# Two-layer trunk with routed experts: split-precision products regrouped, pooling by band matrices, routing folds batched

### Which function is being tuned?

```python
def multiscale_pool(a, w_pool, scale):     # windows 2, 4, 8, 16, one for each of 4 groups
    ...
    pooled = ((cs[:, 1:] - lo_sum) / count - af).astype(a.dtype)
    y = jnp.einsum('bsgc,gcd->bsgd', pooled, w_pool) * scale

def even_mixer(h, ...):
    z = h @ w_in
    a, cq, ckv, kr = jnp.split(z, ...)
    pool = multiscale_pool(a.reshape(b, s, POOL_GROUPS, POOL_CH), pool_w, pool_scale)
    ...                                    # attention on q, k, v from the latents
    return jnp.concatenate([pool, att], axis=-1) @ w_out

def moe_swiglu(h, router, w_gate, w_up, w_down):
    t = h.reshape(b * s, d)
    logits = (t @ router).astype(jnp.float32)
    top_val, top_idx = lax.top_k(logits, TOP_K)
    ...
    for e in range(N_EXPERTS):
        out = out + gates[:, e:e + 1] * swiglu(t, w_gate[e], w_up[e], w_down[e])

# x = x + even_mixer(rms_norm(x)); x = x + swiglu(rms_norm(x))
# x = x + odd_mixer(rms_norm(x));  x = x + moe_swiglu(rms_norm(x)); return rms_norm(x)
```

### What was edited?

- Every projection waits for the high part of its unit first and does all high x high products of the unit, then waits for the low part and does high x low, then low x high. Waits for the low part of the activations move behind as well (`xe_lo`, `ht_lo`, `hid_lo`, `mix_lo`, `hT_lo`). The unit that ends the last round keeps its old order.
- The first 512 columns of layer 0's input projection are computed with tokens on the partitions (two units of 4 slices x 512 columns, before two of 8 x 256 by features). Their pooling is 12 products with band matrices that arrive by DMA. The four shifted additions on GpSimd and the scaling on VectorE go; PSUM is copied out by both engines. The products with `pool_w` move from ahead of the scores to between the two groups of scores. A copy of the key's rotary part goes from VectorE to ScalarE.
- The norm weights are applied in every round as the turned rows leave PSUM, on ScalarE and VectorE, eight instructions each on 128x128 in place of two each on 128x512. The rows stored in HBM are x times 1/rms only, made by ScalarE; `g_row` and its DMA go.
- The tables of the further rounds are folded for all three at once, ahead of the first round's later work. The rows of y are zeroed in layer 0's SwiGLU stage.

```diff
-                pe.wait_ge(lo_ready, n + 1)
+                pe.wait_ge(hi_ready, n + 1)
...
 def project(bank, n):
     for half in range(2):
         hi, lo = unit(n + half)
         if n == 0:
+            pe.wait_ge(xe_hi_ready, rnd * 2 + (half + 1))
+        for k in range(4):
+            mm(bank[:, :], xe_hi[:, 4 * half + k, :], hi[:, k * 512:(k + 1) * 512], start=half + k == 0, stop=False)
+        low_of(n + half)
+        for k in range(4):
+            mm(bank[:, :], xe_hi[:, 4 * half + k, :], lo[:, k * 512:(k + 1) * 512], start=False, stop=False)
+        if n == 0:
             pe.wait_ge(xe_ready, rnd * 2 + (half + 1))
         for k in range(4):
-            kk = 4 * half + k
-            last = product(bank[:, :], (xe_hi[:, kk, :], xe_lo[:, kk, :]), ...)
+            last = mm(bank[:, :], xe_lo[:, 4 * half + k, :], hi[:, k * 512:(k + 1) * 512], start=False, stop=4 * half + k == KD - 1)
         last.then_inc(multiplied, 1)
...
 # pooling, TensorE
+            pe.wait_ge(bands_in, 16)
             for g in range(POOL_G):
-                last = mm(B[6 + g // 2][...], pw[:, g, :], pooled[:, g, :], start=True, stop=True)
+                mm(out[:, at0:mid], a_in[:, 0, ch], bands[:, g, 0:P], start=True, stop=True)
+                mm(out[:, mid:mid + P], a_in[:, 1, ch], bands[:, g, P + PAD:BAND], start=True, stop=False)
+                last = mm(out[:, mid:mid + PAD], a_in[:, 0, ch], bands[:, g, P:P + PAD], start=False, stop=True)
...
 # GpSimd
-            for j in range(MORE):
-                mask = mj[:, j, :].unsqueeze(1).broadcast_to([P, TC, NE])
-                chain(pool.tensor_tensor(fold[:, :, :], mask, slot_of[...], ALU.mult))
-                fold_into(slot_of[:, NE + j, :], fold)
-                chain(pool.tensor_tensor(fold[:, :, :], mask, row_of[...], ALU.mult))
-                fold_into(row_of[:, NE + j, :], fold)
-                chain(pool.tensor_tensor(fold[:, 0:1, :], mj[:, j:j + 1, :], C("eidx").unsqueeze(1), ALU.mult))
-                fold_into(info_f[:, 1 + j:2 + j], fold[:, 0:1, :])
+            for table in (slot_of, row_of):
+                chain(pool.tensor_tensor(fold[:, :, :, :], mask, entries, ALU.mult))
+                for w in (4, 2):
+                    chain(pool.tensor_tensor(fold[:, :, :, 0:w], fold[:, :, :, 0:w], fold[:, :, :, w:2 * w], ALU.add))
+                chain(pool.tensor_tensor(table[:, NE:NE + MORE, :], fold[:, :, :, 0], fold[:, :, :, 1], ALU.add))
...
 # ScalarE, each round; VectorE likewise for xe_lo
-                    A(xe_hi[:, 4 * b:4 * b + 4, :], B[4 + b][:, :].rearrange("p (k s) -> p k s", k=4), ACT.Copy)
+                    for k in range(4 * b, 4 * b + 4):
+                        last = A(xe_hi[:, k, :], B[4 + b][:, ...], ACT.Copy, scale=PR("g_ffn1")[:, k:k + 1])
...
+            for c in range(TC):
+                A(xn[:, c, :], x[:, c, :], ACT.Copy, scale=rstd[:, 3, c:c + 1]).then_inc(hg_ready, 1)
 # VectorE
-            dve.wait_ge(g_row_in, 16)
-                    V.scalar_tensor_tensor(xn[:, c, cols], x[:, c, cols], rstd[:, 3, c:c + 1], g_row[:, cols], ALU.mult, ALU.mult)
```

More of the change, by code:

```diff
@@ L35 @@
 PAD = 16
+BAND = 2 * P + PAD
 A_W = 512
@@ L99, in homes @@
 def homes():
-    out = [u % 2 for u in range(U_OUT0)] + [1, 0, HOME_E, 1]
+    out = [0, 1, 0, 1, HOME_M] + [0, 1, HOME_E, 1]
     for i in range(U_ODD0 + 8 - U_EVEN):
@@ L137, in HT_AT, with pool_bands @@
     return 6 * j + 7 if j < JB - 1 else U_EXP - 2
+def pool_bands():
+    t = np.arange(SEQ)
+    out = np.zeros((P, POOL_G, BAND), np.float32)
+    for g, width in enumerate(POOL_W):
+        inside = (t[:, None] <= t[None, :]) & (t[:, None] > t[None, :] - width)
+        band = inside / np.minimum(t + 1, width)[None, :] - np.eye(SEQ)
+        out[:, g, 0:P + PAD] = band[0:P, 0:P + PAD]
+        out[:, g, P + PAD:] = band[P:, P:]
+    return out
 def constants():
@@ L404, in build @@
             dense_units.append(rows_of(w_in0, sum(LAT_PARTS[:part]) * P, nk, A_W, A_W + LAT))
-        for c in range(2):
-            dense_units.append(rows_of(w_in0, 0, KD, c * 256, c * 256 + 256))
+        for half in range(2):
+            dense_units.append(rows_of(w_in0, half * 512, 4, 0, A_W))
         for c in range(4):
@@ L538, in _ @@
             pool.memset(kr96[:, :, 0:NOPE], 0.0).then_inc(kr96_zeroed, 1)
[L539 to L551, removed]
+            pool.memset(zero[:, :], 0.0).then_inc(zero_ready, 1)
             pool.wait_ge(params_in, 16)
@@ L556, in _ @@
             pool.tensor_tensor(wsT, wsT, C("causal").unsqueeze(1).broadcast_to([P, POOL_G, P]), ALU.mult).then_inc(wsT_ready, 1)
+            pool.wait_ge(multiplied, U_EVEN + 12)
+            pool.wait_ge(zero_ready, 1)
+            for c in range(4):
+                pool.dma_start(y_rows[c * P:(c + 1) * P, :], zero[:, :]).then_inc(y_zeroed, 16)
             pool.wait_ge(x_ready, 8)
@@ L642, in take @@
                 unit_no[0] += 1
-                pe.wait_ge(lo_ready, n + 1)
[L644 to L650, removed]
+                pe.wait_ge(hi_ready, n + 1)
+                return [v.rearrange("p (k n) -> p k n", k=k) for v in (hi_of(n, k * w), lo_of(n, k * w))] + [n + 1]
             def transpose_x(layer, c, b):
@@ L668, in spread_rstd, with tokens_major @@
                 last.then_inc(row_made, 1)
-            def tokens_major(layer, banks, width, parts, turn=False):
+            def tokens_major(layer, banks, width, parts, k_from=0, turn=False):
                 for part, nk in enumerate(parts):
-                    w = take(nk, width)
+                    w_hi, w_lo, lo_at = take(nk, width)
+                    k0 = k_from + sum(parts[:part])
                     for c in range(TC):
+                        out, cols, done = banks[c][:, 0:width], slice(c * P, (c + 1) * P), TC * KD * layer + KD * c + k0
@@ L675, in tokens_major @@
                         for k in range(nk):
[L676 to L681, removed]
+                            pe.wait_ge(hT_act, done + k + 1)
@@ new lines, in tokens_major @@
+                            mm(out, hT_hi[:, k0 + k, cols], w_hi[:, k, :], start=k0 + k == 0, stop=False)
+                        if turn and part == 0 and c == 0:
+                            transpose_x(layer, 1, 0)
+                        pe.wait_ge(lo_ready, lo_at)
+                        for k in range(nk):
+                            mm(out, hT_hi[:, k0 + k, cols], w_lo[:, k, :], start=False, stop=False)
+                        if turn and part == 0 and c == 0:
+                            transpose_x(layer, 1, 1)
@@ L682, in tokens_major @@
+                        for k in range(nk):
+                            pe.wait_ge(hT_dve, done + k + 1)
+                            last = mm(out, hT_lo[:, k0 + k, cols], w_hi[:, k, :], start=False, stop=k0 + k == KD - 1)
                     last.then_inc(multiplied, 1)
             def features_major(layer, bank):
-                w = take(KD, 256)
+                w_hi, w_lo, lo_at = take(KD, 256)
                 for m in range(2):
+                    out, cols, done = bank[:, m * SEQ:(m + 1) * SEQ], slice(m * P, (m + 1) * P), TC * KD * layer + KD
@@ L688, in features_major @@
                     for k in range(KD):
-                        pe.wait_ge(hT_dve, TC * KD * layer + KD + k + 1)
-                        last = product(bank[:, m * SEQ:(m + 1) * SEQ], [v[:, k, m * P:(m + 1) * P] for v in w], [h[:, k, :] for h in (hT_hi, hT_lo)],
-                                       k == 0, k == KD - 1)
+                        pe.wait_ge(hT_act, done + k + 1)
+                        mm(out, w_hi[:, k, cols], hT_hi[:, k, :], start=k == 0, stop=False)
+                    pe.wait_ge(lo_ready, lo_at)
@@ L692, in features_major, with to_width @@
+                    for k in range(KD):
+                        mm(out, w_lo[:, k, cols], hT_hi[:, k, :], start=False, stop=False)
+                    for k in range(KD):
+                        pe.wait_ge(hT_dve, done + k + 1)
+                        last = mm(out, w_hi[:, k, cols], hT_lo[:, k, :], start=False, stop=k == KD - 1)
                 last.then_inc(multiplied, 1)
-            def to_width(w, c, chunk_of, first, last, turn=None):
+            def to_width(w, c, chunk_of, low, first, last, turn=None):
+                w_hi, w_lo, lo_at = w
+                outs = [B[2 * c + half][:, :] for half in range(2)]
+                cols = [slice(half * 512, (half + 1) * 512) for half in range(2)]
@@ L696, in to_width @@
                 for k in range(2):
                     for half in range(2):
[L698 to L701, removed]
-                return ins
-            def back_to_width(n, chunk_of):
+                        mm(outs[half], chunk_of(k, c)[0], w_hi[:, k, cols[half]], start=first and k == 0, stop=False)
@@ new lines, in to_width @@
+                if turn is not None:
+                    transpose_x(turn, 0, 0)
+                pe.wait_ge(lo_ready, lo_at)
+                for k in range(2):
```

(112 more changed lines are left out.)

195 lines of the change are left out of this document (92 added, 103 removed).

### What did one profiled run look like?

One profiled execution on the slowest core, in us unless ns is written; L12 is line 12 of the kernel. 1 busy time (PEld: TensorE's weight loads), 2 busy tenths in 40 slices (PEclk: granted clock), 3 DMA queues, 4 the chain that ended last, 5 costly groups with the idle time before them and its releaser, 6 DMA issues.

```text
span 1381.9 us, 18577 instructions
## 1 busy us (share of the span) xinstructions
PE 1338.9 (97%) x6834; PEld 1133.4 (82%) x6834; DVE 1096.5 (79%) x856; ACT 915.4 (66%) x792; POOL 86.6 (6%) x95
## 2 busy tenths in 40 slices
PE   6899999999989999999999999999999999999997
PEld 6679999979877788888888888888888888888886
DVE  4756555566559788888898888898889889888897
ACT  6355444464566677777777777777777777777775
POOL 0200000000107300000000000000000000000000
PEclk9999999999999999999999999999999999999999
DMA  9325755544079999999999999999999999999992
GB/s 354 118 92 199 245 190 191 176 138 151 18 263 341 399 389 370 380 382 377 390 381 386 358 390 386 360 387 363 397 366 381 385 370 388 376 386 372 395 395 101
DMA packets 194474, 431.33 MB, mean 312 GB/s; under 512 B 7040, under 2 KB 38912, under 8 KB 194304
## 3 DMA queue, kind: packets, MB, share of 16 engines
q1 hardware_dynamic: 190864, 417.65, 82.3%
q0 software_dynamic: 3568, 13.11, 2.4%
HBM read 422.34 MB, written 8.39 MB: 312 GB/s over the span
## 4 chain that ended last, share of the span: by engine, by line
PE 88%; DVE 4%; ACT 3%; POOL 2%; issue 1%; DMA 0%; SPq 0%; DVEq 0%; ACTq 0%; POOLq 0%
PE bank L648 28%; PE bank L650 28%; PE bank L649 28%; PE bank L991 2%; DVE dw_lo L1301 1%; PE bank L752 1%; POOL fold L594 1%; DVE wlo L1670 1%; DVE wlo L1298 0%; ACT dw_hi L1052 0%; DMA x<-in_x 0%; ACT S L1103 0%; PE bank L934 0%; POOL fold L595 0%; PE bank L659 0%
## 5 line engine op out<-in xcount | busy, mean ns | idle before, releaser
L1670 DVE TENSOR_TENSOR wlo<-raw,whi 128x2048 fp32r<-128x2048 f32 x286 | 653.1, 2291 | 93.6 <-ACT whi L1246 92.6
L1246 ACT ACTIVATE whi<-raw 128x2048 fp32r<-128x2048 f32 x286 | 547.7, 1918 | 150.7 <-PE bank L650 150.7
L648 PE MATMUL bank<-whi,xe_hi 128*128 128x512 f32 x896 | 354.5, 396 | 3.4 <-DVE wlo L1670 1.7
L650 PE MATMUL bank<-whi,xe_lo 128*128 128x512 f32 x896 | 349.5, 390 | 0.0
L649 PE MATMUL bank<-wlo,xe_hi 128*128 128x512 f32 x896 | 349.0, 389 | 0.0
L648 PEld LDWEIGHTS bank<-whi,xe_hi 128*128 128x128 f32 x896 | 168.3, 188 | 40.1 <-DVE wlo L1670 5.2
L650 PEld LDWEIGHTS bank<-whi,xe_lo 128*128 128x128 f32 x896 | 168.2, 188 | 35.9
L649 PEld LDWEIGHTS bank<-wlo,xe_hi 128*128 128x128 f32 x896 | 168.4, 188 | 33.3
L648 PE MATMUL bank<-whi,ht_hi 128*128 128x512 f32 x448 | 177.6, 397 | 2.9 <-DVE wlo L1670 2.8
L649 PE MATMUL bank<-wlo,ht_hi 128*128 128x512 f32 x448 | 175.1, 391 | 0.0
L650 PE MATMUL bank<-whi,ht_lo 128*128 128x512 f32 x448 | 175.0, 391 | 0.0
(11 more groups left out here) (313 smaller groups left out, 1388.5 us busy)
## 6 DMA issues: line engine op xcount, KB each, us to landing
raw<-in_od_moe_w_up SPq DMA_DIRECT2D x104, 1024.0 KB, 7.7
raw<-in_od_moe_w_down SPq DMA_DIRECT2D x96, 1024.0 KB, 7.1
raw<-in_od_moe_w_gate SPq DMA_DIRECT2D x88, 1024.0 KB, 7.5
raw_more<-in_od_moe_w_gate SPq DMA_DIRECT2D x24, 1024.0 KB, 7.1
raw_more<-in_od_moe_w_down SPq DMA_DIRECT2D x16, 1024.0 KB, 7.7
raw<-in_ev_ffn_w_gate SPq DMA_DIRECT2D x11, 1024.0 KB, 5.2
raw<-in_ev_ffn_w_up SPq DMA_DIRECT2D x11, 1024.0 KB, 5.5
raw<-in_ev_ffn_w_down SPq DMA_DIRECT2D x11, 1024.0 KB, 4.9
```

The costliest lines, as they stand in the source:

```text
L648: mm(out, a[0], b[0], start=first, stop=False)
L650: return mm(out, a[1], b[0], start=False, stop=last)
L1246: A(whi[:, n % SPLIT, :], raw_of(U_DENSE + n), ACT.Copy).then_inc(hi_ready, 1)
L1670: V.tensor_tensor(wlo[:, n % SPLIT, :], raw_of(U_DENSE + n), whi[:, n % SPLIT, :].bitcast(F32), ALU.subtract).then_inc(lo_ready, 1)
```

### How fast was the old version?

| what | value |
|---|---|
| time, median of 3 runs (lowest to highest) | 1389.49 us (1384.20 to 1392.36) |
| the profiled execution's own time | 1383.93 us |
| its span | 1381.9 us |
| mean granted clock of TensorE | 0.994 |
| TensorE (PE) busy | 1338.9 us, 97% |
| VectorE (DVE) busy | 1096.5 us, 79% |
| ScalarE (ACT) busy | 915.4 us, 66% |
| GpSimd (POOL) busy | 86.6 us, 6% |
| moved by DMA | 431.33 MB, mean 312 GB/s |

### Faster or slower?

Run time went down by 1.5%.

| | before | after |
|---|---|---|
| time, median (lowest to highest) of 4 runs | 1386.98 us (1384.20 to 1392.36) | 1367.02 us (1364.14 to 1369.43) |
| ratio, 95% interval | | 0.9851 (0.9811 to 0.9890) |
| span of the profiled execution | 1381.9 us | 1365.1 us |

The kernel is 20 us faster by the medians and 16.8 us by the two spans. The rest lies between executions: the profiled execution of before (1383.93 us) was one of its fastest.

The account below looks back on a forecast made before the run. TensorE was taken to bound the kernel, gaining only where it stands still. Experts' start 8 us, dense layers 4 and pooling 2 sum to 14 us, giving 1375.5 us, range 1366 to 1385.

Parts of the forecast that it names:

- Folds: At the experts' start, near 450 us: half as many folds, begun some 10 us earlier, end VectorE's wait; 4.3 us, clock included.
- the stored rows: At the experts' start: VectorE's 2.65 us on these rows goes to ScalarE, ending a TensorE wait for weights; 2 us.
- the tokens: At the experts' start: TensorE's 1.7 us wait for the low part of the gathered tokens; 1.5 us gained.
- filled waits: In the dense layers: high x high products fill most of TensorE's 5.9 us of waits for weights' low parts; some 4 us.
- the pooling: Ahead of the pooling product: TensorE's 2.2 us wait shrinks with VectorE relieved of windows and a copy; 2 us.
- Experts' rounds: In the experts' undisturbed window TensorE is busy all 40 us and no matmul goes, so no gain there; 0 us.
- The extra instructions of each round fit into VectorE's slack: In the experts' rounds: VectorE, busy 35.16 us of 40, has room for the added instructions.
- The way to slower, later issue of every matmul: Remaining 930 us: new order delays some 4,300 matmuls, 5 ns each, costing 21 us, giving 1396 us; chance of slower 0.06.

### Why the prediction held in time and direction, and which of its terms were off

The forecast was 1375.5 us (1366 to 1385), 14 us below the earlier median of 1389.49; measured were 1367.02 us, with 1386.98 for the kernel before. The direction and the bound (TensorE, which can gain only where it stands still) were right. The sum was too small (14 us for 16.8 in the spans and 20 in the medians), the time lies 1 us inside the lower end of the range, two terms were mis-sized and one was missing.

- **Main cause.** TensorE hardly stands waiting for VectorE's low parts any more (12.1 us before for those of weights and gathered tokens, 3.4 after), because all high x high products of a unit come first and the wait stands behind them. With only those waits moved back in front, and everything else as changed, the kernel took 1384.31 us; with the old order of the products as well, 1383.44 us, a ratio of 0.9990 (0.9966 to 1.0014) to the kernel before. Without this part the medians show no gain; runs at the same mean clock of 0.994 leave some 3 us (1380.8 us against 1383.9 to 1384.3). Not all of the 17 us that came back are the waits themselves: with the waits in front and the norm weights left out of the second and later rounds the kernel took 1377.12 us, 10.1 us over the changed one.
- **Folds, forecast 4.3 us: right.** VectorE waited 3.59 us for GpSimd's folds (the sums that make the tables of further rounds), and TensorE lost 4.5 us in one step near 450 us, half clock included. In the kernel before with nothing but the folds of all further rounds batched, that step was gone, at a ratio of 0.9972 (0.9949 to 0.9995). The forecast gave fewer folds and an earlier start together as the reason; each alone is enough. Unbatched folds with the early start took 1366.10 us.
- **First expert's start, forecast 2 us for the stored rows and 1.5 for the tokens: 2.5 measured.** From the router's first product to the first expert's it was 15.42 us and is 13.56: the wait for the tokens' low part (1.65 us) is gone, as forecast. Only 0.6 us more were gained by the second transposition of hidden values. The stored rows are the term that fell short: the wait for a weight's low part some 10 us behind the first product was 1.71 us and is still 1.14, though VectorE no longer makes those rows: ahead of that low part it now stands 0.96 us for ScalarE's high part.
- **Dense layers, forecast 4 us for filled waits and 2 for the pooling: 6.9 us in the spans**, and 9.6 in another profiled execution whose kernel is the same up to there, in which one stretch of half clock did not occur. The part mis-sized is the pooling, forecast at 2 us: with the old pooling and its input projection the kernel took 1372.97 us, its span 5.8 us longer, of which, by an estimate from the stages, some 3.5 us are there at full clock; the rest goes with stretches of half clock. The count had taken the wait for `vv` only. It had left out what lies ahead of it: the query up-projection starts at 33.26 us with the new form and at 37.63 with the old one put back, where TensorE waits 0.4 + 1.1 us in the second by-feature unit and 1.0 for the turned latents, spreads 1/rms (0.6), and does the projection in 96 matmuls of 256 columns (11.5 us) and not in 48 of 512 (10.9).
- **Experts' rounds, forecast 0 us: 2.9 measured.** The forecast read the experts as undisturbed, from a window of 40 us (520 to 560) in which TensorE shows as busy throughout. That window holds a round end, and in it a weight load that waited 0.37 us for a low part (at 543.24 us), which TensorE's busy time does not show. Such a wait stood behind each round's turned rows and stands nowhere in the rounds now; a round took 119.01 us and takes 118.78. From the turning of the last round's rows to the end it was 142.3 us and is 140.9. This is the term that was missing altogether.
- **"The extra instructions of each round fit into VectorE's slack": true here, and not for the reason given.** A mean of 35.16 us busy of 40 does not show slack at the point of the round's end where they stand. With the waits in front a round took 119.70 us, and with the norm weights left out of the later rounds 119.03: the instructions cost 0.67 us a round, 4.7 us in seven. The late waits hide them.
- **The way to slower, later issue of every matmul: did not occur.** Six units of 12 matmuls take 16.79 us in both orders.

Why the parts do not add up: the old folds cost 4.5 us, the old pooling 3.5 to 5.8, and weights applied in every round 4.7 where the waits stand in front. With the low parts waited for first, most of what the new folds and pooling gain is met by the weights' cost and by new waits for low parts; the kernel with the waits moved back in front lists 3.4 + 1.8 us of them for weights of the dense layers. That VectorE's low parts then follow as the limit is read from these waits; no run isolates it. How the 6.9 us of the dense layers split between late waits and pooling is not settled closer than the 3 us that one stretch of half clock moves.

### What carries over to other kernels?

Where an operand is split into a high and a low part by two engines in turn, do all products of the high part first and wait for the low part as late as the accumulation allows: here it cost no matmul, took away most of the waits, and hid small additions to the engine that makes the low parts. Read the slack of an engine at the point where the new work stands (here the round's end), not as a mean over a longer window, and look for waits of the weight loads too: a matmul engine that shows as busy throughout can still hide some. A helper's chain that ends just after its consumer asks needs only an earlier start or fewer steps; find when the consumer asks before doing both. Before a difference of a few us between two profiles is put down to a change, compare the granted clock of the stretches in both.

### What did the runs show of the hardware?

GpSimd's small products and additions (128x1 to 128x16) take 0.19 to 0.23 us, or 1.6 to 2.3 us when they fall into one of VectorE's subtractions of two 128x2048 tiles in SBUF (2.29 us each). In the chain before, ten of the 36 fold steps were long ones, and the chain lasted 30 us. The Trainium skill, SBUF — State Buffer, section "SBUF: two separate sides", says that the ports that VectorE and GpSimd share are "an exclusive lock, not a bandwidth split", also for VectorE operations with two SBUF inputs. The trace agrees: the subtractions keep their 2.29 us and the small step ends with them.

The granted clock of TensorE was 0.57 in the window from 70 to 78 us of the kernel after, so mostly the lower of its two levels (1.2 GHz), and 1.00 in the same window of the changed kernel with its folds made one by one, after the same waits of TensorE (0.8, 0.8, 0.2 and 0.7 us between 40 and 70 us). The Trainium skill, TensorE: Matmul & The Clock Gate, section "What's actually happening", tells of a gate between full and half rate set by how busy the array has been. The traces agree in so far as the fall stands right behind waits, and show that a kernel that is the same up to there can escape it: that moved a span by 3 us. The same holds behind the wait of 2.2 us ahead of the old pooling product: to the first scores it is 6.16 us in the kernel before, with the clock at 0.50 in the window from 54 to 56 us, and 4.76 in the kernel before with batched folds, at 1.00.
